# GpSimd does the final scaling of four of eight output tiles in a hybrid decoder step

## The chip, the cores and the metric

The kernel runs on one core of a Trainium2 chip. The metric is the device time of one execution in microseconds, the median of several runs. The engines are TensorE (PE in the profile, its weight loads PEld), VectorE (DVE), ScalarE (ACT), GpSimd (POOL) and SyncE (SP), which here issues the DMAs.

## The reference

One step of a decoder layer: a normalised input projection, multi-scale retention and latent attention, an output projection with a residual add, then a gated convolutional FFN with a residual add, and a last normalisation. The change touches only the last lines:

```python
f, buf = conv_ffn(rmsnorm(hp, g_ffn[l]), ...)      # ends with  (silu(g) * a) @ w_down
hp = hp + f
y_prompt = rmsnorm(hp[:, N_META:], g_final)        # 1024 rows of 1024 values
# rmsnorm(x, g) = x * rsqrt(mean(x * x) + EPS) * g
```

So each of the 1024 prompt rows is scaled by one number of its own and then, value by value, by the vector g_final.

## The kernel before, in words

The work around the change is the second half of the function `conv_ffn`: the down projection of 2816 hidden values onto 1024 outputs. The output, `y_acc`, is held in on-chip memory as 8 tiles of 128 rows by 1024 columns. It starts as the residual rows and gets the products added to it.

The product is computed with Strassen's seven products. There are 77 steps (`STEPS`): product p = 0 to 6, and within each, t = 0 to 10. A step has a block `a` (128 x 512 activations) and a block `w` (128 x 512 weights). Every block is split into a high part, rounded, and a low part, the rest, so that full precision is kept. The work of step i on each engine:

- SP loads blocks into a ring of four slots per lane.
- VectorE: `join(i)` combines blocks where a product needs a difference (line 2806 in product 6, for the `w` side), then `lo_a(i)` (line 2811) and `lo_w(i)` (line 2816) subtract the high part from the block.
- ScalarE: `split_d(i)` writes the high part of `a` (line 2590) and of `w` (line 2592). For `w` of product 6 it must wait for the join. The high and low parts live in rings of four slots (`NR`), so the high part of step i waits for TensorE to have finished step i - 4.
- TensorE: twelve matmuls of 512 columns (`tile_passes`, lines 3042 to 3044), four output banks times three passes.

The loop over i on VectorE also carries other work, each piece placed by the step number. `add_piece` (line 2824) adds a finished bank of the previous product to `y_acc`. Tiles 0 to 3 are complete when product 5 is added, in steps 70 to 73. ScalarE then squares and sums each of them and takes the root (lines 2611, 2617). At the end of steps 73, 74, 75 and 76 VectorE calls `norm_rows` for tile 0, 1, 2 and 3: a reciprocal of 128 x 1 (line 2834) and then one instruction that multiplies the tile by that number and by `g_final` (line 2836). It increments the semaphore `normed`.

TensorE treats the last three steps (74 to 76) apart: it waits until all low parts of all 77 steps are there, then runs bank by bank through the three steps, 36 matmuls, so that banks (tiles 4 to 7) finish one after another. VectorE adds each bank to its tile, ScalarE sums and takes the root, VectorE normalises tiles 4 to 7. SP stores the tiles in order 0 to 7, each store behind a wait on `normed`; it issues nothing else by then. GpSimd has no work in the down projection at all: its last instructions are the `keep` copies of the stage before.

Of the kernel before, what the change touches and what calls it, by code (L numbers as in the profile page):

```python
# [25 lines left out]
ALU = mybir.AluOpType  # L26
# [3 lines left out]
P = 128  # L30
D = 1024
# [2071 lines left out]
def conv_ffn(kit, x, y, xs, xp, ident, xh, xl, xh_at, xl_at, par, h_rows, a_rows, ys, yp, room):  # L2103
# [11 lines left out]
    with ExitStack() as c:  # L2115
        uo, few, pick, now, eps = room.uo, room.few, room.pick, room.now, room.eps
        ss_a, ss_b, eb, sd, rs = room.sums
# [11 lines left out]
        y_acc = later.take("fd_y", [P, KD, D])  # L2129
        lanes = later.take("fd_lanes", [P, 3, NL, 512])  # L2130
        g_final = later.take("fd_g", [P, D])
# [31 lines left out]
            "silu", "act", "a_stored", "few_set", "few_done",  # L2163
            "h_in", "g_in", "hi_a", "hi_w", "lo_a", "lo_w", "joined", "stepped", "tiled", "added",
            "st_turned", "st_out", "quads_set", "few_summed", "few_added",
            "sq_a", "sq_b", "based", "rooted", "inverted", "normed", "stored")}
        kab_in = [kit.sem(f"fd_kab{i}") for i in range(HF)]
        lane_in = [[kit.sem(f"fd_lane{i}_{s}") for s in range(NL)] for i in range(3)]
        S["wa"], S["wg"] = room.wa, room.wg
# [4 lines left out]
        def wait_past(eng, sem, count):  # L2174

            if not isinstance(count, int) or count > 0:
                eng.wait_ge(sem, count)

        def splits(n):

            return 4 * n if isinstance(n, int) and n <= 2 else n * 7 - 6

        def plain(n):
            return isinstance(n, int) and n < 2
# [92 lines left out]
        with nc.Block() as block:  # L2277
            @block.sync
            def _(sp):
# [98 lines left out]
                        sp.wait_ge(S["normed"], 1)  # L2378
                        sp.dma_start(ys, hs[:]).then_inc(S["stored"], 16)
                for tile in range(KD):  # L2380
                    sp.wait_ge(S["normed"], tile + 2)
                    sp.dma_start(yp[P * tile:P * (tile + 1), :], y_acc[:, tile, :]).then_inc(S["stored"], 16)
                sp.wait_ge(S["stored"], 16 * (2 * len(state_rows) + 1 + KD))

            @block.gpsimd
            def _(pool):
                def sums(n):

                    done = splits(n)
                    base = (n - 2) * 4  # L2390
                    pool.wait_ge(S["wa"], n * 16 + 16)
                    pool.wait_ge(S["wg"], n * 16 + 16)
                    wait_past(pool, S["lo"], splits(n))
                    pool.tensor_tensor(chain, A21, A22, ALU.add).then_inc(S["sums"], 1)
                    pool.wait_ge(S["lo"], done + 2)
                    pool.tensor_tensor(chain, chain, A11, ALU.subtract).then_inc(S["sums"], 1)
                    pool.wait_ge(S["sums"], base + 2)
                    pool.wait_ge(S["lo"], done + 3)
                    pool.tensor_tensor(chain, A12, chain, ALU.subtract).then_inc(S["sums"], 1)
                    pool.tensor_tensor(A21, A11, A21, ALU.subtract).then_inc(S["sums"], 1)  # L2400

                def params(n, m, i):

                    kd, ch = K[i], n + NF * i
                    wait_past(pool, S["conv_" + kd], n)
                    pool.tensor_copy(now[:, m, i, :], par[:, bass.ds(ch, 1), 16:20].rearrange("p a r -> p (a r)"))
                    pool.tensor_copy(u[:, i, 0:UW].rearrange("p (b r) -> p b r", b=DEC_B)[:, :, 0:2],
                                     par[:, bass.ds(ch, 1), 0:16].rearrange("p a (b r) -> p (a b) r", b=DEC_B)
                                     ).then_inc(S["par_" + kd], 1)

                def keep(n, i):

                    kd, ch = K[i], n + NF * i
                    if plain(n):
                        pool.wait_ge(S["ua1" if i == 0 else "ug1"], n + 1)
                        pool.wait_ge(S["ua2" if i == 0 else "ug2"], n + 1)
                    elif i == 0:
                        pool.wait_ge(S["ua1b"], n - 1)
                        pool.wait_ge(S["ua2b"], n - 1)
                    else:  # L2420
                        pool.wait_ge(S["ug1"], n + 1)
                        pool.wait_ge(S["ug2b"], n - 1)
                    pool.tensor_copy(uo[:, bass.ds(ch, 1), 0:2].rearrange("p a r -> p (a r)"),
                                     u[:, i, UALL - 2:UALL])
                    pool.tensor_copy(
                        uo[:, bass.ds(ch, 1), 2:NO].rearrange("p a (b r) -> p (a b) r", b=DEC_B),
                        u[:, i, 0:UW].rearrange("p (b r) -> p b r", b=DEC_B)[:, :, DEC_T:DEC_T + 2]
                        ).then_inc(S["kept_" + kd], 1)

                def step(n, m):  # L2430
                    sums(n + 1)
                    keep(n, 0)
                    keep(n, 1)
                    params(n + 1, 1 - m, 0)
                    params(n + 1, 1 - m, 1)

                op_gpsimd(pool)
                pool.wait_ge(op.ready, 2 * NT)
                pool.memset(xh[:, :, 2 * HALF - 6:2 * HALF].bitcast(F32), 0.0)
                pool.memset(xl[:, :, 2 * HALF - 6:2 * HALF].bitcast(F32), 0.0).then_inc(S["pad"], 1)  # L2440
                pool.wait_ge(op.h_stored, 16 * NT)
                pool.memset(eps[:], EPS).then_inc(S["eps_set"], 1)
                for half in range(2):
                    mm = pool.tensor_tensor(pick[:, half, :], ident[:, half * NS:(half + 1) * NS],
                                            ident[:, (half + 2) * NS:(half + 3) * NS], ALU.add)
                mm.then_inc(S["pick"], 1)
                pool.wait_ge(norm.turned, 2 * NT)
                params(0, 0, 0)
                params(0, 0, 1)
                keep(0, 0)  # L2450
                params(1, 1, 0)
                keep(0, 1)
                params(1, 1, 1)
                sums(2)
                keep(1, 0)
                keep(1, 1)
                params(2, 0, 0)
                params(2, 0, 1)
                step(2, 0)
                step(3, 1)  # L2460
                with pool.Fori(2, PAIRS - 1) as it:
                    step(it * 2, 0)
                    step(it * 2 + 1, 1)
                step(NF - 2, 0)
                keep(NF - 1, 0)
                keep(NF - 1, 1)

            @block.scalar
            def _(act):
# [235 lines left out]
            def _(dve):  # L2705
# [123 lines left out]
                    dve.tensor_scalar(eb[0:r, col:col + 1], ss_b[0:r, col:col + 1], 1.0 / D, EPS, ALU.mult, ALU.add  # L2829
                                      ).then_inc(S["based"], 1)  # L2830

                def norm_rows(k, r, col, rows_to):
                    dve.wait_ge(S["rooted"], k + 1)
                    dve.reciprocal(rs[0:r, col:col + 1], sd[0:r, col:col + 1]).then_inc(S["inverted"], 1)
                    dve.wait_ge(S["inverted"], k + 1)
                    dve.scalar_tensor_tensor(out=rows_to, in0=rows_to, scalar=rs[0:r, col:col + 1], in1=g_final[0:r, :],  # L2836
                                             op0=ALU.mult, op1=ALU.mult).then_inc(S["normed"], 1)
# [53 lines left out]
                for i in range(5, len(STEPS)):  # L2891
                    join(i)
                    lo_a(i)
                    lo_w(i)
                    p, t = STEPS[i]
                    if i == 8:
                        dve.wait_ge(S["few_done"], PAIRS)
                        dve.wait_ge(S["m2"], NF - 2)
                        dve.tensor_copy(quads[:], banks[:, STRIPS, :]).then_inc(S["quads_set"], 1)
                    if i == HF + 2:  # L2900
                        dve.wait_ge(S["h_in"], 16 * (1 + KD))
                        for half in range(2):
                            dve.wait_ge(S["few_summed"], half + 1)
                            part = hs[:, half * 512:(half + 1) * 512]
                            dve.tensor_tensor(part, banks[0:NS, SUM_BANKS[half], :], part, ALU.add
                                              ).then_inc(S["few_added"], 1)
                    if i == HF + 8:
                        base_part(0, NS, KD)
                    if i == HF + 12:
                        dve.wait_ge(S["g_in"], 16)  # L2910
                        norm_rows(0, NS, KD, hs[:])
                    if p and 4 <= t < 8:
                        if t == 4:
                            dve.wait_ge(S["stepped"], p * HF)
                        add_piece(p - 1, t - 4)
                    for ahead in (3, 4):
                        m = i - HF * (ahead + 1) - 6
                        if 0 <= m < 4:
                            tile = piece(ahead, m)[0]
                            base_part(1 + tile, P, tile)  # L2920
                    m = i - HF * 6 - 7
                    if 0 <= m < 4:
                        norm_rows(1 + m, P, m, y_acc[:, m, :])
                for m in range(4):
                    dve.wait_ge(S["tiled"], m + 1)
                    add_piece(6, m)
# [331 lines left out]
```

## Time and profile before

| what | value |
|---|---|
| median of 3 runs | 1559.54 us |
| lowest and highest | 1558.19 and 1562.17 us |
| profiled execution, its span | 1559.5 us (no other time is recorded for it) |
| PE busy | 1470.4 us, 94% |
| PEld busy | 1252.2 us, 80% |
| DVE busy | 805.6 us, 52% |
| ACT busy | 590.2 us, 38% |
| POOL busy | 395.1 us, 25% |

The span runs from the first to the last instruction of the profiled execution. The slices of the page show POOL at zero in the last eight of 40 slices, PE at nine tenths or more until the last slice and at seven tenths in it. Starts and durations below are in microseconds from the start of the span. On one engine an instruction can be recorded as starting some 0.08 us before the one ahead of it ends.

### The profile page before, as it was taken

What the parts mean: (1) busy time and instruction counts of PE and PEld (TensorE: products, weight loads), DVE (VectorE), ACT (ScalarE), POOL (GpSimd) and SP (SyncE); (2) the same over time, 40 slices, a digit from 0 to 9 for tenths busy, and PEclk for the clock granted to TensorE, in tenths of its full rate; (3) what the DMA queues carried; (4) which work ended last, traced back from release to release, by engine and by line L of the source; (5) the groups of instructions that cost most, each with busy time, mean ns of one, the idle gap of its engine ahead of it and who ended that gap; (6) DMA issues with size and microseconds to landing.
All of it is one profiled execution on the core that took longest, in us unless ns stands there. A gap on an engine that the chain in (4) does not pass through costs nothing. (4 is left out here: it accounts for less than half of the span.)

```text
span 1559.5 us, 26516 instructions
## 1 busy us (share of the span) xinstructions
PE 1470.4 (94%) x9613; PEld 1252.2 (80%) x9613; DVE 805.6 (52%) x1466; ACT 590.2 (38%) x1264; POOL 395.1 (25%) x520
## 2 busy tenths in 40 slices
PE   5999999999989979888999899999999999999997
PEld 5987877666867867556888899999999999787786
DVE  4522200144456644332159566556655665688877
ACT  5430111223333323222046344445444544543454
POOL 1136620130030014524002434344444442000000
PEclk9999999998989999988999999999999999999999
DMA  7421223424240005544331332332233334754764
GB/s 236 152 99 51 94 104 129 145 92 135 82 111 1 1 22 159 169 151 102 89 115 55 108 97 81 108 108 81 74 100 108 108 92 169 273 192 157 255 222 162
DMA packets 143279, 186.79 MB, mean 120 GB/s; under 512 B 22931, under 2 KB 89732, under 8 KB 142998
## 3 DMA queue, kind: packets, MB, share of 16 engines
q1 hardware_dynamic: 138382, 175.68, 34.9%
q0 software_dynamic: 4800, 9.84, 2.2%
q8 instruction: 58, 0.95, 0.3%
q14 instruction: 39, 0.32, 0.1%
HBM read 149.25 MB, written 36.19 MB: 119 GB/s over the span
## 5 line engine op out<-in xcount | busy, mean ns | idle before, releaser
L2937 PE MATMUL p_ff<-s_xh,s_ff_rhi 128*128 128x266 f32 x608 | 176.6, 291 | 13.9 <-DVE s_ff_u L2735 11.1
L2937 PE MATMUL p_ff<-s_ff_th,s_ff_rhi 128*128 128x266 f32 x640 | 184.7, 289 | 0.9 <-ACT s_ff_u L2522 0.6
L2939 PE MATMUL p_ff<-s_ff_tl,s_ff_rhi 128*128 128x266 f32 x640 | 183.2, 286 | 0.0
L2940 PE MATMUL p_ff<-s_ff_th,s_ff_rlo 128*128 128x266 f32 x640 | 183.1, 286 | 0.0
L2939 PE MATMUL p_ff<-s_xl,s_ff_rhi 128*128 128x266 f32 x608 | 175.0, 288 | 0.0
L2940 PE MATMUL p_ff<-s_xh,s_ff_rlo 128*128 128x266 f32 x608 | 175.0, 288 | 0.0
L118 PE MATMUL p_ip<-s_ip_hi,s_xh 128*128 128x512 f32 (+2 forms) x400 | 149.0, 373 | 3.6 <-DVE s_xl L216 3.6
L120 PE MATMUL p_ip<-s_ip_hi,s_xl 128*128 128x512 f32 (+2 forms) x400 | 148.1, 370 | 0.0
L119 PE MATMUL p_ip<-s_ip_lo,s_xh 128*128 128x512 f32 (+2 forms) x400 | 148.0, 370 | 0.0
L2937 PEld LDWEIGHTS p_ff<-s_xh,s_ff_rhi 128*128 128x128 f32 x608 | 116.0, 191 | 24.5 <-DVE s_ff_rlo L2709 13.0
L3042 PE MATMUL p_ff<-s_fd_wh,s_fd_ah 128*128 128x512 f32 x308 | 122.2, 397 | 5.4 <-DVE s_fd_wl L2816 4.2
L2937 PEld LDWEIGHTS p_ff<-s_ff_th,s_ff_rhi 128*128 128x128 f32 x640 | 120.9, 189 | 2.9 <-issue 1.6
L2939 PEld LDWEIGHTS p_ff<-s_ff_tl,s_ff_rhi 128*128 128x128 f32 x640 | 121.2, 189 | 0.0
L2940 PEld LDWEIGHTS p_ff<-s_ff_th,s_ff_rlo 128*128 128x128 f32 x640 | 121.1, 189 | 0.0
L3044 PE MATMUL p_ff<-s_fd_wh,s_fd_al 128*128 128x512 f32 x308 | 120.9, 392 | 0.0
L3043 PE MATMUL p_ff<-s_fd_wl,s_fd_ah 128*128 128x512 f32 x308 | 120.6, 391 | 0.0
L2940 PEld LDWEIGHTS p_ff<-s_xh,s_ff_rlo 128*128 128x128 f32 x608 | 116.2, 191 | 0.0
L2939 PEld LDWEIGHTS p_ff<-s_xl,s_ff_rhi 128*128 128x128 f32 x608 | 115.9, 191 | 0.0
L2709 DVE TENSOR_TENSOR s_ff_rlo<-s_ff_scr,s_ff_rhi 128x512 fp32r<-128x512 f32 x60 | 49.3, 822 | 107.6 <-ACT s_ff_rhi L2494 107.6
L118 PEld LDWEIGHTS p_ip<-s_ip_hi,s_xh 128*128 128x128 f32 x400 | 75.9, 190 | 16.6 <-DVE s_xl L216 4.0
L119 PEld LDWEIGHTS p_ip<-s_ip_lo,s_xh 128*128 128x128 f32 x400 | 76.0, 190 | 11.2
L120 PEld LDWEIGHTS p_ip<-s_ip_hi,s_xl 128*128 128x128 f32 x400 | 75.9, 190 | 11.1
(315 smaller groups left out, 3119.4 us busy)
## 6 DMA issues: line engine op xcount, KB each, us to landing
s_ff_raw<-in_w_up SPq DMA_DIRECT2D x44, 512.0 KB, 4.7
s_fd_lanes<-in_w_down SPq DMA_DIRECT2D x77, 256.0 KB, 3.6
s_fd_lanes<-a_rows SPq DMA_DIRECT2D x66, 256.0 KB, 3.5
a_rows<-s_ff_cv SPq DMA_DIRECT2D x22, 512.0 KB, 3.0
s_ff_scr<-in_w_down SPq DMA_DIRECT2D x11, 1024.0 KB, 5.9
s_ip_raw<-in_w_in SPq DMA_DIRECT2D x4, 2048.0 KB, 8.9
s_pages<-in_cache_kv_latent SPq DMA_DIRECT2D x60, 128.0 KB, 2.3
s_pages<-in_cache_kv_latent POOLq DMA_DIRECT2D x52, 128.0 KB, 2.5
```

The source lines that it names most:

```text
L118: pe.matmul(out, hi_w, hi_x, start=first, stop=False)
L119: pe.matmul(out, hi_w, lo_x, start=False, stop=False)
L120: return pe.matmul(out, lo_w, hi_x, start=False, stop=last)
L2709: dve.tensor_tensor(rlo[:, s, :], split_source(n, p), rhi[:, s, :].bitcast(F32), ALU.subtract).then_inc(S["lo"], 1)
L2937: pe.matmul(out, rhi[:, s, ks_], hi_cols(k), start=first and k == 0, stop=False, skip_group_check=True)
L2939: pe.matmul(out, rhi[:, s, ks_], lo_cols(k), start=False, stop=False, skip_group_check=True)
L2940: mm = pe.matmul(out, rlo[:, s, ks_], hi_cols(k), start=False, stop=last and k == 3, skip_group_check=True)
L3042: pe.matmul(out, ah[:, r, ts], wh[:, r, :], start=first, stop=False, skip_group_check=True)
L3043: pe.matmul(out, ah[:, r, ts], wl[:, r, :], start=False, stop=False, skip_group_check=True)
L3044: return pe.matmul(out, al[:, r, ts], wh[:, r, :], start=False, stop=last, skip_group_check=True)
```

## The change

For tiles 0 to 3 VectorE keeps only the reciprocal, now a function `invert`. GpSimd waits for it (`inverted`) and does the scaling in two passes: the tile times the per-row number, spread over 1024 columns, then the tile times `g_final`. SP waits for GpSimd's semaphore `pool_normed` for tiles 0 to 3 and for `normed`, counted anew, for tiles 4 to 7. Nothing else is changed.

```diff
                 for tile in range(KD):
-                    sp.wait_ge(S["normed"], tile + 2)
+                    if tile < 4:
+                        sp.wait_ge(S["pool_normed"], tile + 1)
+                    else:
+                        sp.wait_ge(S["normed"], tile - 2)
                     sp.dma_start(yp[P * tile:P * (tile + 1), :], y_acc[:, tile, :]).then_inc(S["stored"], 16)
@@ gpsimd, after its last keep
+                pool.wait_ge(S["g_in"], 16)
+                for tile in range(4):
+                    pool.wait_ge(S["inverted"], tile + 2)
+                    pool.tensor_tensor(y_acc[:, tile, :], y_acc[:, tile, :],
+                                       rs[:, tile:tile + 1].to_broadcast([P, D]), ALU.mult
+                                       ).then_inc(S["pool_scaled"], 1)
+                    pool.wait_ge(S["pool_scaled"], tile + 1)
+                    pool.tensor_tensor(y_acc[:, tile, :], y_acc[:, tile, :], g_final[:, :], ALU.mult
+                                       ).then_inc(S["pool_normed"], 1)
@@ vector
-                def norm_rows(k, r, col, rows_to):
+                def invert(k, r, col):
                     dve.wait_ge(S["rooted"], k + 1)
                     dve.reciprocal(rs[0:r, col:col + 1], sd[0:r, col:col + 1]).then_inc(S["inverted"], 1)
+
+                def norm_rows(k, r, col, rows_to):
+                    invert(k, r, col)
                     dve.wait_ge(S["inverted"], k + 1)
                     dve.scalar_tensor_tensor(out=rows_to, in0=rows_to, scalar=rs[0:r, col:col + 1], in1=g_final[0:r, :],
                                              op0=ALU.mult, op1=ALU.mult).then_inc(S["normed"], 1)
@@ vector, the loop over the steps
                     m = i - HF * 6 - 7
                     if 0 <= m < 4:
-                        norm_rows(1 + m, P, m, y_acc[:, m, :])
+                        invert(1 + m, P, m)
```

## Rows read from the trace of the kernel before

**Rows 1.** The page, part 4: the chain that ended last, shares by engine.

```profile
PE 7%; DVE 5%; ACT 2%; issue 1%; DMA 0%; SPq 0%; ACTq 0%; DVEq 0%
```

**Rows 2.** Chain that ended last, in order of time, 1520 to 1560 (start, us, what).

```profile
1532.09 1.29 DVE s_fd_y L2836
```

**Rows 3.** Timeline, TensorE, 1530 to 1552 (start, us, engine, line, what, [idle before]).

```profile
1533.08 0.39 PE L3044 MATMUL p_ff<-s_fd_wh,s_fd_al 128*128 128x512 f32 x1
...
1539.88 0.39 PE L3044 MATMUL p_ff<-s_fd_wh,s_fd_al 128*128 128x512 f32 x1
1542.29 0.47 PE L3042 MATMUL p_ff<-s_fd_wh,s_fd_ah 128*128 128x512 f32 x1 [2.02 <-DVE s_fd_wl L2816]
...
1551.93 0.39 PE L3044 MATMUL p_ff<-s_fd_wh,s_fd_al 128*128 128x512 f32 x1
```

**Rows 4.** Timeline, VectorE, from the reciprocal of step 73 on.

```profile
1531.91 0.15 DVE L2834 RECIPROCAL s_ff_rs<-s_ff_sd 128x1 f32<-128x1 f32 x1
1532.09 1.29 DVE L2836 SCALAR_TENSOR_TENSOR s_fd_y<-s_fd_y,s_ff_rs,s_fd_g 128x1024 f32<-128x1024 f32 x1
1533.30 0.68 DVE L2806 TENSOR_TENSOR s_fd_lanes<-s_fd_lanes,s_fd_kb 128x512 f32<-128x512 f32 x1
...
1534.68 0.69 DVE L2816 TENSOR_TENSOR s_fd_wl<-s_fd_lanes,s_fd_wh 128x512 fp32r<-128x512 f32 x1
...
1536.69 0.68 DVE L2806 TENSOR_TENSOR s_fd_lanes<-s_fd_lanes,s_fd_kb 128x512 f32<-128x512 f32 x1
...
1541.45 0.69 DVE L2816 TENSOR_TENSOR s_fd_wl<-s_fd_lanes,s_fd_wh 128x512 fp32r<-128x512 f32 x1
...
1549.08 1.28 DVE L2836 SCALAR_TENSOR_TENSOR s_fd_y<-s_fd_y,s_ff_rs,s_fd_g 128x1024 f32<-128x1024 f32 x1
```

**Rows 5.** Timeline, ScalarE, the high part of w of step 74.

```profile
1534.02 0.63 ACT L2592 ACTIVATE s_fd_wh<-s_fd_lanes 128x512 fp32r<-128x512 f32 x1 [1.23 <-DVE s_fd_lanes L2806]
```

**Rows 6.** Timeline, SP, the last store.

```profile
1555.86 0.33 SPq L2382 DMA_DIRECT2D out_y_prompt<-s_fd_y  x1
```

**Rows 7.** Groups of GpSimd by form, whole span (count, then busy us, mean ns).

```profile
L457 POOL TENSOR_TENSOR s_ip_t<-s_ip_t 128x512 f32<-128x512 f32 x16 | 20.6, 1288 | 33.8 <-DVE s_ip_t L534 33.8
L461 POOL TENSOR_TENSOR s_ip_stage<-s_ip_t,s_decay 128x512 f32<-128x512 f32 x16 | 16.7, 1041 | 1.3
...
L457 POOL TENSOR_TENSOR s_ip_t<-s_ip_t 112x256 f32<-112x256 f32 x2 | 1.5, 739 | 1.7 <-DVE s_ip_t L534 1.7
L461 POOL TENSOR_TENSOR s_ip_stage<-s_ip_t,s_decay 112x256 f32<-112x256 f32 x2 | 1.2, 616 | 0.2
```

**Rows 8.** Timeline, VectorE and GpSimd at once, both with two inputs on chip.

```profile
920.76 1.29 POOL L2400 TENSOR_TENSOR s_ff_raw<-s_ff_raw 128x512 f32<-128x512 f32 x1
921.50 1.10 DVE L2709 TENSOR_TENSOR s_ff_rlo<-s_ff_scr,s_ff_rhi 128x512 fp32r<-128x512 f32 x1 [1.51 <-ACT s_ff_rhi L2494]
...
1023.93 1.85 POOL L2394 TENSOR_TENSOR s_ff_scr<-s_ff_raw 128x512 f32<-128x512 f32 x1 [2.86 <-DMA s_ff_raw<-in_w_up]
1023.94 0.69 DVE L2709 TENSOR_TENSOR s_ff_rlo<-s_ff_raw,s_ff_rhi 128x512 fp32r<-128x512 f32 x1 [0.94 <-ACT s_ff_rhi L2494]
```

**Rows 9.** Timeline, the same with VectorE reading a matmul bank.

```profile
1029.85 0.70 DVE L2735 TENSOR_TENSOR s_ff_u<-p_ff,s_ff_u 128x532 f32<-128x532 f32 x1
1030.01 1.27 POOL L2399 TENSOR_TENSOR s_ff_scr<-s_ff_raw,s_ff_scr 128x512 f32<-128x512 f32 x1 [1.47 <-DVE s_ff_rlo L2709]
```

**Rows 10.** Timeline, a small GpSimd copy between two VectorE instructions.

```profile
1016.00 1.34 DVE L2753 SCALAR_TENSOR_TENSOR s_ff_cv<-s_ff_u,s_ff_now,s_ff_cv 128x1072 f32<-128x1072 f32 x1
...
1016.12 1.27 POOL L2425 COPY s_ff_uo<-s_ff_u 128x16 f32 x1
...
1017.25 0.69 DVE L2709 TENSOR_TENSOR s_ff_rlo<-s_ff_raw,s_ff_rhi 128x512 fp32r<-128x512 f32 x1
```

**Rows 11.** Windows: busy us and count of PE, PEld, DVE, ACT, POOL; granted clock; DMA share; GB/s.

```profile
713.60:717.00 3.40, 3.40 (x8) 2.72 (x9) 3.40 (x3) 2.21 (x5) 3.40 (x3) 0.50 0.77 86
...
1543.00:1547.00 4.00, 4.00 (x12) 3.13 (x12) 1.23 (x2) 0.70 (x2) 0.00 (x0) 0.57 0.34 135
```

More of the change, by code:

```diff
@@ L2165, in conv_ffn @@
             "st_turned", "st_out", "quads_set", "few_summed", "few_added",
-            "sq_a", "sq_b", "based", "rooted", "inverted", "normed", "stored")}
+            "sq_a", "sq_b", "based", "rooted", "inverted", "normed", "pool_scaled", "pool_normed", "stored")}
         kab_in = [kit.sem(f"fd_kab{i}") for i in range(HF)]
```

## The prediction

> **What bounds the kernel now.** I read the page first. Its chain shares [rows 1] give little for the whole span, so I asked for the chain in order of time over the last 40 us. For the last steps of the down projection it leaves TensorE and goes back and forth between VectorE and ScalarE, with three of the four scalings in it, the first at 1532.09 [rows 2], before it returns to TensorE. The timeline of TensorE shows why: the last matmul of step 73 starts at 1539.88 and ends at 1540.27, and the next one, the first of the 36 that close the kernel, starts at 1542.29, having stood 2.02 us for VectorE's last low part [rows 3]. So at this place VectorE sets the end, not TensorE. Its rows [rows 4] show what a step costs there: join to join is 1536.69 - 1533.30 = 3.39 us, of which the scaling takes about 1.2 us (1532.09 to the next join at 1533.30). After the restart everything follows in a fixed chain: 36 matmuls (the last starts at 1551.93 [rows 3]), the adds, two more scalings, the last store issued at 1555.86 [rows 6], the end at 1559.5. From restart to end it is 1559.5 - 1542.29 = 17.2 us.
>
> **What is removed.** Four instructions of 1.29 us leave VectorE, 1.2 us each in its order. If nothing took their place, step 74's join would start at about 1532.07, right behind the reciprocal, in place of 1533.30. TensorE's matmuls go every 0.2267 us (30 of them from 1533.08 to 1539.88 [rows 3]), twelve make 2.72 us per step, and VectorE's rest of a step is 3.39 - 1.2 = 2.19 us, so TensorE would not stop and would begin the 36 matmuls at 1540.11, 2.2 us earlier. Rival 2 takes this up.
>
> **What is added.** Eight GpSimd passes of 128 x 1024. Their length is not in the trace, so I draw a line through the nearest rows [rows 7]. With two full inputs: 1288 ns at 512 columns, 739 ns at 256, so 2.14 ns a column, and 1288 + 512 x 2.14 = 2.38 us at 1024. With one full input and a broadcast one: 1041 and 616 ns, 1.66 ns a column, 1.89 us at 1024. Bounds: the first pass may be as slow as the second (2.38), or its one number per row may be cheaper than the broadcast of the row (down to 1.04 us, the 512-column row as it stands). I take 1.9 and 2.38, the rows of the same kind. GpSimd has nothing else to do, so these passes are free as long as they hold nobody up.
>
> The Trainium skill (GPSIMD Engine Reference, section 3.1) gives about 2.6 cycles per element for a two-input instruction, since both inputs come through one read port; by its 4497 ns at 2048 columns either pass would be an estimated 2.3 us. The row of the broadcast form (1041 against 1288 ns) speaks against that for the first pass; by the page the result would come out about 1.2 us later than mine.
>
> **What the passes collide with.** VectorE's join, lo_a and lo_w each read two tensors from on-chip memory, as the passes do. The trace has such meetings. A GpSimd instruction runs 920.76 to 922.05; VectorE's, started at 921.50, ends at 922.60, so 1.10 us instead of 0.69, and just 0.55 after GpSimd's end [rows 8]. The other way round: VectorE's ends at 1024.63 and GpSimd's, begun at the same moment, ends at 1025.78, 1.15 later, its full 1.29 less 0.14 [rows 8]. So they run one after the other. When VectorE reads a matmul bank instead, both keep their length [rows 9], so the adds of line 2824 are free of it. And when GpSimd waits while VectorE has instructions back to back, GpSimd comes through at the end of the first one: the copy ends at 1017.39, the first VectorE instruction at 1017.34, though the second was recorded from 1017.25 [rows 10]. I take from it that each side gets its turn. It is a copy of 16 columns only; that it holds for a pass of 1024 is my choice.
>
> The Trainium skill (SBUF — State Buffer, section on the two separate sides) has the rule in general: a VectorE instruction with two on-chip inputs and a GpSimd instruction that reads on-chip memory exclude each other for the whole instruction. It covers the broadcast pass, which in this trace never meets such a VectorE instruction. By the rule both passes block; if only the second did, the third rival below would hold.
>
> **The sum.** In the steps 74 to 76 the engines take turns, from the start of a join: join 0.68; pass 1, waiting since the reciprocal, 1.90 - 0.14 = 1.76; lo_a, waiting, 0.55; pass 2, 2.38 - 0.14 = 2.24; lo_w, waiting, 0.55. That is 5.78 us. Then the reciprocal, 0.10 net of the overlap, and the next join: 5.88 us per step against 3.39 before. ScalarE's high parts are ready inside the blocked times: the high part of `w` follows the join by 0.04 us and takes 0.63 [rows 5], and that of `a` waits for no VectorE instruction, only for TensorE to free a slot, which it does as before. The order of pass 2 and lo_a doesn't matter to the sum, as long as both passes come before lo_w.
>
> Joins start at 1532.07, 1537.95 and 1543.83; the last lo_w ends at 1543.83 + 5.78 = 1549.61, against 1541.45 + 0.69 = 1542.14 now. Difference +7.5 us: two periods longer by 2.49 each, the last stretch from join to lo_w 5.78 instead of 2.07 (3.7 more), less the 1.23 by which the first join comes earlier. TensorE restarts at 1549.8, 0.15 behind the last lo_w as now, and stands 9.5 us instead of 2.0.
>
> Granted clock: after the stop of 2.02 us the clock is at 0.57 from 1543 to 1547, mostly the lower level of 1.2 GHz, and from the first to the last of the 36 matmuls it takes 1551.93 - 1542.29 = 9.64 us where 35 x 0.2267 = 7.93 would do, 1.7 more. After an earlier stop of 3.63 us eight matmuls of the same form run at 0.50 [rows 11]. That is 8 x (0.425 - 0.227) = 1.6 us, much the same, so I add nothing for the longer stop; the bound upward is 1 us more, half again the slow stretch.
>
> Behind the restart: GpSimd's passes for tile 3 run from 1549.8 to about 1554.2. VectorE's first scaling of the tail stands at 1549.08 [rows 4] and moves to 1556.6, so they don't meet. In between it has only adds from banks. SP's queue: the four stores of tiles 0 to 3 move from right behind VectorE's scalings to about 1537.4, 1543.3, 1549.2 and 1554.2. Behind that wait stand only the other stores, and the first of these is due at about 1557.9, so they wait for nothing new. The last store keeps its distance of 3.6 us to the end. The added waits on GpSimd have only its own passes behind them.
>
> Total: 1559.5 + 7.5 = 1567.0 us. The span of the profiled execution and the median (1559.54) are the same within 0.1, so this is the forecast of the median.
>
> **Rivals.**
> 1. VectorE goes first wherever it has an instruction ready, and GpSimd slips only into its gaps. There is a gap of about 0.07 us in each step, where VectorE waits for ScalarE's high part. Then one pass per step gets in: pass 1 in step 74 (to 1534.5), pass 2 in step 75 (1537.0 to 1539.3), the next in step 76 (1541.2 to 1542.9). The last lo_w ends at about 1543.5, 1.4 us later than now, and 11 us of passes are left, which meet the scalings of the tail: each of the first two can wait up to 2.4 us. 1.4 plus 0 to 2.5: 1561 to 1563.5, say 1562.5. For it: two-input VectorE instructions show no lengthening behind the small copies [rows 10]; against it: the copies did end at once.
> 2. No collision: the passes run beside VectorE. This is the case on the other side. TensorE goes on at 1540.11 (2.2 us earlier) and, never having stopped, keeps its clock, which saves the 1.7 us; the tail is otherwise the same: 1559.5 - 3.9 = 1555.6. It decides as soon as the last lo_w ends before 1540.1. Against it stand the pairs of [rows 8], and their like in every round of that stage.
> 3. Only the full two-input pass collides. Pass 1 is then beside lo_a and lo_w, and pass 2 (from 1534.1) holds the join of the next step until 1536.95. By steps: lo_w of 75 ends at 1538.4, pass 2 of the next tile falls between join and lo_a of step 76, and the last lo_w ends at about 1542.5: +0.4, so 1560.
> 4. The forecast's mechanism with worse sizes: pass 1 at 2.38 adds 3 x 0.48 = 1.4, the clock 1 more, together 1569.5; and lighter, pass 1 at 1.04 takes away 2.6: 1564.5.
>
> **How the numbers follow.** Forecast with its sizes (1564.5 to 1569.5, rival 4 included) 0.70; rival 1 0.14; rival 2 0.06; rival 3 0.07; something slower than 1570, such as a pass of more than 2.4 us, 0.03. The likeliest is 1567.0. The range leaves out rival 2, half of rival 3 and what is above 1570: 1560.0 to 1570.5. About 0.3%, 4.7 us, is what a measurement of this kernel can tell from no change: below 1554.9 faster, above 1564.2 slower. Rival 2 at 1555.6 counts half as faster: 0.03. Rivals 1 and 3, the other half of 2, and a little of rival 4's light end are within: 0.27. Slower: 0.70.
>
> **What would show it.** VectorE's lo_a and lo_w of steps 74 to 76 at about 2.3 and 2.8 us each instead of 0.69; the period from join to join 5.9; GpSimd's passes at 1.9 and 2.4 net of waiting, with their ends alternating with VectorE's; TensorE idle for about 9.5 us before its last 36 matmuls, which then take about 10 us; the distance from its restart to the end still 17.2. Lengthened passes and short VectorE instructions would mean rival 1; no stop of TensorE, rival 2; a long join and a short lo_a, rival 3. The prediction is wrong if a waiting pass doesn't get its turn between two VectorE instructions, or if the passes release the memory before they end.

## The result and the profile after

The changed kernel takes 1570.09 us (median of 5 runs, 1568.67 to 1573.83) against 1559.95 us for the kernel before (5 runs, 1558.19 to 1562.17). The ratio is 1.005 with a 95% interval of 1.0032 to 1.0068: slower by 5 to 10.6 us. The profiled execution has a span of 1568.4 us and took 1570.09 us, so 1.7 us lies outside the span.

First the chain that ended last, in order of time, for the changed kernel (start, us, what). It answers to [rows 2].

```profile
1534.17 2.13 DVE s_fd_al L2823
1536.30 2.81 DVE s_fd_wl L2828
...
1542.08 2.75 DVE s_fd_wl L2828
...
1547.70 2.83 DVE s_fd_wl L2828
1550.67 0.77 PE p_ff L3057
```

The scaling has gone from the chain, and lo_a and lo_w have grown from 0.69 us to 2.1 to 2.8 us, three to four times their length. The timeline of VectorE shows it, to be held against [rows 4]:

```profile
1533.26 0.15 DVE L2846 RECIPROCAL s_ff_rs<-s_ff_sd 128x1 f32<-128x1 f32 x1
1533.33 0.68 DVE L2818 TENSOR_TENSOR s_fd_lanes<-s_fd_lanes,s_fd_kb 128x512 f32<-128x512 f32 x1
...
1539.11 0.67 DVE L2818 TENSOR_TENSOR s_fd_lanes<-s_fd_lanes,s_fd_kb 128x512 f32<-128x512 f32 x1
1539.70 2.38 DVE L2823 TENSOR_TENSOR s_fd_al<-s_fd_lanes,s_fd_ah 128x512 fp32r<-128x512 f32 x1
1542.00 2.82 DVE L2828 TENSOR_TENSOR s_fd_wl<-s_fd_lanes,s_fd_wh 128x512 fp32r<-128x512 f32 x1
...
1544.82 0.67 DVE L2818 TENSOR_TENSOR s_fd_lanes<-s_fd_lanes,s_fd_kb 128x512 f32<-128x512 f32 x1
...
1547.70 2.82 DVE L2828 TENSOR_TENSOR s_fd_wl<-s_fd_lanes,s_fd_wh 128x512 fp32r<-128x512 f32 x1
```

And GpSimd in the same stretch, first tile 1, then tile 3:

```profile
1539.27 2.26 POOL L2473 TENSOR_TENSOR s_fd_y<-s_fd_y,s_ff_rs 128x1024 f32<-128x1024 f32 x1 [0.70 <-DVE s_ff_rs L2846]
1541.61 2.67 POOL L2477 TENSOR_TENSOR s_fd_y<-s_fd_y,s_fd_g 128x1024 f32<-128x1024 f32 x1
...
1550.68 1.89 POOL L2473 TENSOR_TENSOR s_fd_y<-s_fd_y,s_ff_rs 128x1024 f32<-128x1024 f32 x1 [0.70 <-DVE s_ff_rs L2846]
1552.65 2.37 POOL L2477 TENSOR_TENSOR s_fd_y<-s_fd_y,s_fd_g 128x1024 f32<-128x1024 f32 x1
```

Read the ends one after another: join 1539.78, pass 1 1541.53, lo_a 1542.08, pass 2 1544.28, lo_w 1544.82. Each ends 1.75, 0.55, 2.20 and 0.54 us behind the one before it. No two of them advance at once, and the one that comes next is each time the one with the earlier recorded start: pass 1 (1539.27) ahead of lo_a (1539.70), pass 2 (1541.61) ahead of lo_w (1542.00). So these rows don't tell turns that alternate by rule from turns in order of arrival. Tile 3's passes, which meet no such instruction, have their bare lengths, 1.89 and 2.37 us.

TensorE's last stop and its last matmul, against [rows 3], and the granted clock (third number from the right) behind the stop, against [rows 11]:

```profile
1541.24 0.39 PE L3059 MATMUL p_ff<-s_fd_wh,s_fd_al 128*128 128x512 f32 x1
1550.67 0.77 PE L3057 MATMUL p_ff<-s_fd_wh,s_fd_ah 128*128 128x512 f32 x1 [9.05 <-DVE s_fd_wl L2828]
...
1560.88 0.39 PE L3059 MATMUL p_ff<-s_fd_wh,s_fd_al 128*128 128x512 f32 x1
```

```profile
1550.70:1555.10 4.40, 4.40 (x11) 3.43 (x12) 0.21 (x1) 0.00 (x0) 4.24 (x2) 0.50 0.31 123
1555.10:1561.00 5.90, 5.90 (x27) 4.79 (x25) 4.18 (x7) 3.01 (x9) 0.00 (x0) 0.98 0.36 149
```

The time at which the first reciprocal begins differs from one to the next: 1531.91, 1538.22 and 1533.02 in three traces of the kernel before, 1533.26 and 1538.54 in two of the changed one. Nothing of the change runs ahead of it. So in what follows kernels are compared by the stretch from the start of that reciprocal (tile 0) to the end of the span. It is 1559.5 - 1531.91 = 27.59 us in the trace before and 1568.4 - 1533.26 = 35.14 us after: 7.55 us more.

### The profile page after: what moved, and what is told of

The parts are those of the page before. It is cut to its first block and busy times, and to the rows that moved or that the text cites. A ratio compares the mean times of both kernels' runs of the same rounds, so it can differ in the third digit from the quotient of the medians.

```text
span 1568.4 us, 26521 instructions
## 1 busy us (share of the span) xinstructions
PE 1472.2 (94%) x9613; PEld 1253.1 (80%) x9613; DVE 812.7 (52%) x1462; ACT 590.2 (38%) x1264; POOL 418.7 (27%) x528
## 5 line engine op out<-in xcount | busy, mean ns | idle before, releaser
L445 POOL TENSOR_TENSOR s_ip_lo<-s_ip_raw,s_ip_hi 128x512 fp32r<-128x512 f32 (+2 forms) x44 | 53.7, 1223 | 117.8 <-ACT s_ip_hi L478 117.7
```

Of the source, the lines that this page charges most:

```text
L445: pool.tensor_tensor(w_lo[:, g % 2, k, 0:w], w_raw[:, k, 0:w], w_hi[:, g % 2, k, 0:w].bitcast(F32), ALU.subtract).then_inc(lo_split, 1)
```

## The experiments

All experiments change only the last steps. "Stretch" is the time just defined. Each ratio is to executions of the kernel before that were taken beside it, with medians of 1563.49 to 1565.07 us. Where no ratio is given, the kernel ran once and is compared by its trace.

**Neither engine scales tiles 0 to 3.** GpSimd's block is taken out, SP waits on `inverted`. Tiles 0 to 3 are stored unscaled. Lines left out of this and the following edits are marked by `...`.

```diff
-                pool.wait_ge(S["g_in"], 16)
-                for tile in range(4):
-                    ...
@@ sync, tiles 0 to 3
-                        sp.wait_ge(S["pool_normed"], tile + 1)
+                        sp.wait_ge(S["inverted"], tile + 2)
```

> Leaves tiles 0 to 3 unscaled: neither engine scales them, the reciprocals stay. Turn-taking theory (the passes and VectorE's two-input instructions exclude each other, and that is the whole loss): lo_a and lo_w of steps 74 to 76 back to 0.69 us, TensorE does not stop before its last 36 matmuls (under 0.3 us), its clock stays at the upper level, and from the first reciprocal (tile 0) to the end of the span it is 23.7 us where before has 27.6 and the changed kernel 35.1; in all some 3.9 us under before, about 1556. Rival (the loss comes from the new semaphores, SP's waits or something upstream): a stop of TensorE of more than 1 us remains and the time is above before.

Measured: stretch 1557.7 - 1533.98 = 23.72 us, no recorded stop of TensorE, lo_a and lo_w at 0.69. The ratio is 0.9982 (0.9972 to 0.9992), some 2.8 us under before: the stretch came out as the 23.7 expected, the gain less than the 3.9. With the passes gone, the loss and the old stop are gone too, and SP's waits on `inverted` cost nothing. This kernel no longer uses `pool_normed`; the one with writes, below, does, and has no stop either. This is VectorE in steps 75 and 76 of this kernel; it now waits for ScalarE, which waits for TensorE:

```profile
1537.61 0.69 DVE L2814 TENSOR_TENSOR s_fd_al<-s_fd_lanes,s_fd_ah 128x512 fp32r<-128x512 f32 x1 [0.76 <-ACT s_fd_ah L2593]
...
1540.94 0.69 DVE L2819 TENSOR_TENSOR s_fd_wl<-s_fd_lanes,s_fd_wh 128x512 fp32r<-128x512 f32 x1
```

**One pass at a time.** Of the two GpSimd instructions only the broadcast one is left (the multiplication by `g_final` is left out), or only the one with `g_final` (the per-row number is left out). The first edit:

```diff
                     pool.tensor_tensor(y_acc[:, tile, :], y_acc[:, tile, :],
                                        rs[:, tile:tile + 1].to_broadcast([P, D]), ALU.mult
-                                       ).then_inc(S["pool_scaled"], 1)
-                    pool.wait_ge(S["pool_scaled"], tile + 1)
-                    pool.tensor_tensor(y_acc[:, tile, :], y_acc[:, tile, :], g_final[:, :], ALU.mult
                                        ).then_inc(S["pool_normed"], 1)
```

> Leaves the multiplication by g_final out for tiles 0 to 3: GpSimd runs only the broadcast pass. Turn-taking theory: pass 1 blocks as pass 2 does; lo_a of steps 74 to 76 takes 2.1 to 2.4 us, lo_w 0.69, join to join 3.6 us, last lo_w some 10.9 us after the join of step 74, TensorE stops for about 2.7 us, about 0.7 us over before. Rival (only a pass with two full inputs blocks): lo_a at 0.69, no stop, about 4 us under before.

> Leaves the multiplication by the per-row number out for tiles 0 to 3: GpSimd runs only the pass with g_final. Turn-taking theory: lo_a of steps 74 to 76 takes 2.6 to 2.9 us, lo_w 0.69, join to join 4.1 us, last lo_w 12.3 us after the join of step 74, TensorE stops for about 4.2 us, about 2 us over before. Together with the kernel that runs pass 1 alone, the two extensions must add up to those of the changed kernel (join to join 5.8). Rival (VectorE goes first): lo_a at 0.69 in two of three steps and the GpSimd pass lengthened to over 3.5 us.

Measured: with pass 1 alone (first fence) lo_a takes 2.38 us and lo_w 0.68; join to join 3.57 us; TensorE stops for 2.56 us; stretch 1560.9 - 1534.43 = 26.47. With pass 2 alone (second fence) lo_a takes 2.88, join to join is 4.07, the stop 4.01, the stretch 1563.4 - 1533.89 = 29.51.

```profile
1538.65 2.38 DVE L2820 TENSOR_TENSOR s_fd_al<-s_fd_lanes,s_fd_ah 128x512 fp32r<-128x512 f32 x1
1540.96 0.68 DVE L2825 TENSOR_TENSOR s_fd_wl<-s_fd_lanes,s_fd_wh 128x512 fp32r<-128x512 f32 x1
...
1545.35 0.47 PE L3054 MATMUL p_ff<-s_fd_wh,s_fd_ah 128*128 128x512 f32 x1 [2.56 <-DVE s_fd_wl L2825]
```

```profile
1538.62 2.88 DVE L2819 TENSOR_TENSOR s_fd_al<-s_fd_lanes,s_fd_ah 128x512 fp32r<-128x512 f32 x1
1541.43 0.68 DVE L2824 TENSOR_TENSOR s_fd_wl<-s_fd_lanes,s_fd_wh 128x512 fp32r<-128x512 f32 x1
...
1546.27 0.47 PE L3053 MATMUL p_ff<-s_fd_wh,s_fd_ah 128*128 128x512 f32 x1 [4.01 <-DVE s_fd_wl L2824]
```

Against the first trace of before, with its 27.59, these stretches are 1.1 us shorter and 1.9 longer, where 0.7 and 2 longer were expected; of the first miss 1.6 us are the clock, since the 36 matmuls take 8.02 us with pass 1 alone and 9.64 in that trace and with pass 2 alone.

The broadcast pass excludes VectorE just as the full one does, which ends rival 3. What each adds to lo_a is its own length less 0.2. The extensions add up: (2.38 - 0.69) + (2.88 - 0.69) = 3.88 us, and in the changed kernel lo_a and lo_w together take 2.38 + 2.82 - 1.38 = 3.82 us more than bare. Rival 1 (VectorE first) falls too: in steps 75 and 76 lo_a followed the join without a gap and the pass, which had been waiting for longer, still got in between. The Trainium skill states the exclusion (SBUF — State Buffer, section on the two separate sides); these traces agree, with 0.55 us from GpSimd's end to VectorE's.

**What kind of GpSimd instruction does it.** In place of the two passes, per tile, four writes of zeros, or two copies of the tile, into the block `ka`, which is dead by then. The tiles stay unscaled.

```diff
                     pool.wait_ge(S["inverted"], tile + 2)
-                    ...
+                    if tile:
+                        pool.wait_ge(S["pool_normed"], tile)
+                    for k in range(4):
+                        mm = pool.memset(ka[:, 2 * k:2 * k + 2, :], 0.0)
+                    mm.then_inc(S["pool_normed"], 1)
@@ the copies, in place of the loop over k
+                    for k in range(2):
+                        mm = pool.tensor_copy(ka[:, 2 * k:2 * k + 2, :], y_acc[:, tile, :].rearrange("p (m n) -> p m n", m=2))
```

> Leaves tiles 0 to 3 unscaled: in place of the two passes GpSimd writes zeros, four times 128 x 1024 per tile, into a block that nobody reads any more; it reads nothing. If it is reading from on-chip memory that excludes VectorE's two-input instructions: lo_a and lo_w stay at 0.69 us, the four writes take about 3.8 us per tile unlengthened, TensorE doesn't stop, about 4 us under before. If any GpSimd instruction excludes them: lo_a or lo_w up to 1.6 us, join to join over 4 us.

> Leaves tiles 0 to 3 unscaled: in place of the two passes GpSimd copies the tile twice, one input each, to a block that nobody reads any more. If every reading GpSimd instruction excludes VectorE's two-input instructions: lo_a and lo_w lengthened by about the length of a copy (1 to 1.3 us at 1024 columns) less 0.1 each, join to join 4 to 4.6 us. If only two-input GpSimd instructions do: 0.69 us each and no stop of TensorE.

Measured, the writes first (GpSimd, then VectorE's lo_w of step 74 and join of step 76), then the copies (lo_a and lo_w of step 75, then tile 3's two copies, unhindered):

```profile
1537.69 14.95 POOL L2476 MEMSET s_fd_ka<- 128x1024 f32 x16 [204.73 <-DVE s_ff_rs L2845]
...
1538.93 0.69 DVE L2827 TENSOR_TENSOR s_fd_wl<-s_fd_lanes,s_fd_wh 128x512 fp32r<-128x512 f32 x1
...
1542.32 0.67 DVE L2817 TENSOR_TENSOR s_fd_lanes<-s_fd_lanes,s_fd_kb 128x512 f32<-128x512 f32 x1
```

```profile
1540.59 1.52 DVE L2822 TENSOR_TENSOR s_fd_al<-s_fd_lanes,s_fd_ah 128x512 fp32r<-128x512 f32 x1
1542.03 1.52 DVE L2827 TENSOR_TENSOR s_fd_wl<-s_fd_lanes,s_fd_wh 128x512 fp32r<-128x512 f32 x1
...
1547.23 2.02 POOL L2476 COPY s_fd_ka<-s_fd_y 128x1024 f32<-128x1024 f32 x2 [0.68 <-DVE s_ff_rs L2845]
```

Sixteen writes run 14.95 us without a break over the steps 74 to 76 and beyond, 0.93 us each, and VectorE keeps its 0.69 us throughout; no stop of TensorE, stretch 1561.4 - 1537.41 = 23.99 us. GpSimd being busy, or writing, does no harm here. A copy, with one input, does: lo_a and lo_w take 1.52 us each, join to join 3.55 us, a stop of 2.51 us, stretch 1562.8 - 1536.37 = 26.43. Join to join was expected at 4 to 4.6. The copy takes 1.01 us, the short end of my range, and each costs VectorE 0.83; and what is left of the step, 3.55 - 2 x 0.83 = 1.89 us, is less than the 2.19 that the prediction had for it.

**GpSimd scales tile 3 only.** VectorE keeps `norm_rows` for tiles 0 to 2. This is VectorE's part of the edit; GpSimd's loop runs over tile 3 alone, and SP waits for `pool_normed` at tile 3 only.

```diff
-                    if 0 <= m < 4:
-                        invert(1 + m, P, m)
+                    if 0 <= m < 3:
+                        norm_rows(1 + m, P, m, y_acc[:, m, :])
+                    elif m == 3:
+                        invert(1 + m, P, m)
```

> Complete computation: VectorE scales tiles 0, 1 and 2 as before, GpSimd only tile 3, whose passes begin behind the last lo_w, where VectorE has only adds from matmul banks for some 5 us. Turn-taking theory: passes at their bare 1.89 and 2.37 us, VectorE's adds at 0.69, TensorE's stop 2.0 us as before, no difference to before within 0.5 us: moved work costs nothing here and gains nothing, since the scaling of tile 3 was behind the last lo_w already. Rival (a GpSimd pass costs wherever it stands): 1 to 3 us over before.

Measured: ratio 0.9996 (0.9978 to 1.0015). GpSimd's passes, the add that VectorE does beside them, and TensorE's stop in its trace:

```profile
1544.24 1.89 POOL L2473 TENSOR_TENSOR s_fd_y<-s_fd_y,s_ff_rs 128x1024 f32<-128x1024 f32 x1 [215.53 <-DVE s_ff_rs L2846]
1546.21 2.41 POOL L2477 TENSOR_TENSOR s_fd_y<-s_fd_y,s_fd_g 128x1024 f32<-128x1024 f32 x1
...
1546.50 0.69 DVE L2836 TENSOR_TENSOR s_fd_y<-p_ff,s_fd_y 128x512 f32<-128x512 f32 x1 [2.40 <-PE p_ff L3061]
```

```profile
1544.17 0.47 PE L3059 MATMUL p_ff<-s_fd_wh,s_fd_ah 128*128 128x512 f32 x1 [2.02 <-DVE s_fd_wl L2828]
...
1552.19 0.39 PE L3061 MATMUL p_ff<-s_fd_wh,s_fd_al 128*128 128x512 f32 x1
```

Where VectorE has only adds from banks, these keep their 0.69 us and the passes nearly their bare length (1.89 and 2.41), and no time is lost. But the stretch was 1559.7 - 1533.78 = 25.92 us, 1.7 us under that of the trace before, where I had expected none. The stop is the same, 2.02 us; the matmuls behind it take 8.02 us from first to last, against 9.64. That is the clock: granted at 1.00 from 1544.10 to 1552.60, where [rows 11] has 0.57 over 4 us behind the same stop. It asks for more traces of the kernel before.

**The kernel before, two more traces; the changed one, a second.** No edit.

> The kernel before, once more, for its trace. Theory: whether the clock falls after its TensorE stop of 2.0 us differs from one execution to the next (in the first trace it did, in the version with GpSimd on tile 3 alone, with the same stop, it did not). Then the stretch from first reciprocal to end is either 27.6 us (36 last matmuls over 9.6 us) or 25.9 us (8.0 us), with the same chain of instructions. Rival (the clock falls every time in this kernel): 27.6 again.

> The kernel before a third time, with the same two outcomes: 27.6 us from first reciprocal to end with the clock down, 25.9 us with it up. If all three traces show the fall, the theory that it differs between executions is in doubt.

> The changed kernel again, for a second trace and more executions. Its TensorE stop is 9 us, over four times as long, so the clock falls every time: 35.1 us from first reciprocal to end again, within 0.3. Against before the median is then 7.5 us (before with the clock down) to 9.2 us (clock up) higher, so a ratio of 1.005 to 1.006. Rival (what lies ahead of the down projection differs too): the ratio comes out over 1.007 or the stretch at another length.

Measured: both further traces of before have the stop of 2.02 us, the clock up behind it (windows of the 8 us behind the restart, one fence for each) and a stretch of 25.98 us (1564.2 - 1538.22 and 1559.0 - 1533.02).

```profile
1548.60:1556.60 8.00, 7.99 (x35) 6.66 (x36) 5.50 (x8) 2.86 (x9) 0.00 (x0) 1.00 0.26 104
```

```profile
1543.40:1551.40 8.00, 8.00 (x35) 6.65 (x36) 5.51 (x8) 2.87 (x9) 0.00 (x0) 1.00 0.26 104
```

The changed kernel's second trace has the stop and the fall again:

```profile
1555.95 0.76 PE L3057 MATMUL p_ff<-s_fd_wh,s_fd_ah 128*128 128x512 f32 x1 [9.05 <-DVE s_fd_wl L2828]
```

Its stretch is 1574.1 - 1538.54 = 35.56 us, 0.16 outside what was expected, with 10.63 us from the first to the last of the 36 matmuls. Its ratio in these runs is 1.0068 (1.0047 to 1.0089), above the expected 1.005 to 1.006 and below the rival's 1.007, with an interval that holds both. So the base of my sum was the one trace in three in which the clock fell behind the short stop. Over all kernels here, stops of 2.0 to 2.6 us were followed by the fall once in six traces, stops of 4.0 and 9.05 us three times in three. What decides it at 2.0 us stays open, and how often it happens isn't known from so few traces.

**A version that beats both.** By the same account one thing pays: nothing that holds VectorE up ahead of the last lo_w. So VectorE keeps all scalings, and those that don't fit before TensorE runs dry are moved behind it. The first version puts tile 1 right behind the last lo_w and tiles 2 and 3 behind the tail's first two adds; the second one fills the gap that the first one's trace showed. The comments in the edit are not in the kernel.

```diff
-                    m = i - HF * 6 - 7
-                    if 0 <= m < 4:
-                        norm_rows(1 + m, P, m, y_acc[:, m, :])
+                    if i == HF * 6 + 7:
+                        norm_rows(1, P, 0, y_acc[:, 0, :])
+                norm_rows(2, P, 1, y_acc[:, 1, :])
+                norm_rows(3, P, 2, y_acc[:, 2, :])     # second version; in the first behind the add of m = 0
                 for m in range(4):
                     dve.wait_ge(S["tiled"], m + 1)
                     add_piece(6, m)
+                    if m == 0:                         # first version: m < 2, tiles 2 and 3
+                        norm_rows(4, P, 3, y_acc[:, 3, :])
```

> Complete computation, GpSimd not used: VectorE scales tile 0 in step 73 as before, tiles 1, 2 and 3 only behind the last lo_w, between the adds of the tail. By the same theory the loss and the possible gain are both a matter of what VectorE does ahead of the last lo_w: TensorE doesn't stop (under 0.3 us), its clock stays up, VectorE becomes the bound of the tail with its last scaling ending near 1552 on the clock of before's trace; 3.5 to 4 us under before, about 1556. Rival (the tail's scalings are late now: VectorE's order in the tail costs what the loop gives back): within 1 us of before.

> Complete computation, GpSimd not used: tile 0 scaled in step 73, tiles 1 and 2 right behind the last lo_w, tile 3 behind the first add of the tail. The version before it, with tile 1 alone there, left VectorE 1.41 us idle ahead of the first add and then ran 1.3 us behind the version without scaling. Here that gap takes tile 2: from the first reciprocal to the end of the span 23.7 to 23.9 us, as without any scaling of tiles 0 to 3, against 25.0 there and 25.9 to 27.6 for the kernel before; 2 to 4 us under before. Rival (the tail is bound by VectorE's total of instructions and not by that gap): 25 us again.

Measured: the first version has no stop of TensorE, but a stretch of 1557.8 - 1532.78 = 25.02 us and a ratio of 0.999 (0.9978 to 1.0002), which isn't clear of no change: the expected 3.5 to 4 us were missed. The rival named there, that the order in the tail costs what the loop gives back, is the nearer one: VectorE is idle for 1.41 us ahead of the tail's first add (first fence) and then the bound, one scaling too late. In the second version (second fence) the gap is filled, the stretch is 1557.3 - 1533.61 = 23.69 us, as with no scaling at all, and the ratio is 0.9976 (0.996 to 0.9991).

```profile
1543.23 0.69 DVE L2824 TENSOR_TENSOR s_fd_y<-p_ff,s_fd_y 128x512 f32<-128x512 f32 x1 [1.41 <-PE p_ff L3046]
```

```profile
1542.76 1.28 DVE L2836 SCALAR_TENSOR_TENSOR s_fd_y<-s_fd_y,s_ff_rs,s_fd_g 128x1024 f32<-128x1024 f32 x1
1544.05 0.69 DVE L2824 TENSOR_TENSOR s_fd_y<-p_ff,s_fd_y 128x512 f32<-128x512 f32 x1
```

## Why the prediction was right, and where it was short

The mechanism was the forecast one, step by step.

- Lengths of the passes: 1.9 and 2.38 us forecast from the line through two shapes, 1.89 and 2.37 measured. The estimate of 2.3 us for either pass, from the Trainium skill's figure for a two-input instruction (GPSIMD Engine Reference, section 3.1), is near for the full pass and doesn't hold for the broadcast one. With 2.3 for both, the forecast would have been 3 x 0.4 - 3 x 0.08 = 1.0 us later, not the 1.2 that the prediction names.
- Turns: 1.76, 0.55, 2.24, 0.55 forecast, 1.75, 0.55, 2.20, 0.54 measured. The choice to carry the turn-taking of a 16-column copy [rows 10] over to a 1024-column pass held.
- Join to join: 5.88 forecast, 5.78 and 5.71 measured. The reciprocal hides more than I took: the next join starts 0.07 us after it begins, not 0.16.
- TensorE's stop: 9.5 forecast, 9.05 measured. The last lo_w comes 1550.52 - 1533.33 = 17.19 us behind step 74's join, forecast 17.54.
- Clock: nothing added, up to 1 us allowed. From first to last of the 36 matmuls it is 1560.88 - 1550.67 = 10.21 us, 0.6 over before's 9.64, and 1.0 over in the second trace.
- The tail and SP's order: no meeting with tile 3's passes, as forecast; from the last matmul's start to the end 7.57 us before and 7.52 after.

The sum of these, 7.5, met the 7.55 between the two first traces. That it met it so closely is in part luck: the stop was 0.45 us shorter than forecast and the matmuls behind it 0.57 longer, and the two cancel.

Yet the forecast of 1567.0 was 3.1 us under the median, 0.4 inside the upper end of its range. The mis-sized term is the base, 1559.5. It is the span of the profiled execution, and I took it for a time. In the twelve other profiled executions, which have both numbers, the time is 1.6 to 1.7 us above the span, so this one took about 1561.2 (worked out, since its time isn't listed), and the forecast from there is 1561.2 + 7.5 = 1568.7. That its span equalled the median of 1559.54 was a coincidence: its time lay about 1.6 us above that median, and it was an execution in which the clock fell behind the 2.0 us stop (1.6 us), which in the two others it didn't. Seen from those two, the same 1.6 us belong to the change: against 25.98 us the changed kernel's 35.14 and 35.56 are 9.2 and 9.6 us longer. These are two views of one correction and don't add up.

The 1.4 us that are left lie ahead of the change. In the profiled execution of the changed kernel, which is also its median, the first reciprocal starts 1.35 us later than in that of before (1533.26 against 1531.91). The three traces of before differ by up to 6.3 us there, so chance is enough to explain it, but what makes them differ is not shown. The measured difference of the medians is 10.1 us with an interval from 5.0 to 10.6, which holds 7.55, 9.2 and 9.6 alike.

Rival 2, no collision, is what the kernel without scaling shows as a ceiling: 23.72 us, 3.9 under the first trace of before as worked out, but only 2.3 under the other two, for the same reason.

## What to carry to other kernels

An idle engine is not free help if it reads the same memory as the one that is behind: here, per tile, 4.3 us of GpSimd passes took the place of 1.3 us of VectorE, and for the three tiles ahead of the last lo_w 3.8 of the 4.3 us stood in VectorE's way. Look for places where the busy engine reads matmul banks only, or, better, where it waits; here the order of VectorE's own work gave the gain that the second engine didn't. Whether GpSimd could take one or two of the other tiles behind the last lo_w, as it took tile 3 at no cost, was not tried. Before summing against one trace, check by a second whether the clock behind a short stop is the usual case.

## What I had not expected of the hardware

- A GpSimd copy with one input blocks VectorE's two-input instructions as well (0.69 to 1.52 us), while GpSimd's writes of the same size (0.93 us each, sixteen in a row) don't lengthen them at all.
- The same stop of TensorE, 2.02 us, was followed by a granted clock of 0.57 over 4 us in one trace and of 1.00 in three others.
- Three executions of one kernel reached the first reciprocal of the last steps at 1531.91, 1533.02 and 1538.22 us: what lies ahead of the part studied moves by more than most of the effects in it.
